# Routing tile by tile and the shared down products behind the first pair of expert blocks, in a two-layer mixer and mixture-of-experts kernel

## The diff under test

- Modulation vectors (three vectors for each stream) are no longer spread by TensorE and ScalarE: VectorE puts them in order, one DMA stores them to DRAM, another reads them back with every partition getting all of them, into `qkreg`.
- The router's products are turned: the router weights are the stationary operand and 128 tokens move; two column groups take even and odd slices, and a product with a constant matrix `fold` adds them and turns the result back. It is done tile by tile, between the output products and among the shared gate and up products.
- The experts are chosen tile by tile on VectorE. The weights of the last tile, and the first half of the shared hidden layer, stand later in its order. Half of the 12 one-hot operations of a tile become one wide operation.
- The shared gate and up products are cut at column `cut` into those of the first tiles and those of the rest.
- The shared down products, all tiles, stand behind the first expert turn, and TensorE waits there until they are read. The second turn's second expert uses the slot of the shared weights, which is loaded after them. The pairs swap slots: even turns use `qkreg` and `vreg`, odd turns the halves of `wreg`.
- The scratch of the routing moves from `hreg` and `tmp` to part of the constants, which is loaded anew at the start of layer 1. The first loads of layer 1 wait for the very last down products of layer 0.

```diff
+        ws_at = COFF["levels"][0]
+        ws = cst[:, ws_at:ws_at + 4096]
+        sm, rsc = ws[:, 0:320], ws[:, 320:1344]
+        OH_all, PR_tile, rTs = ws[:, 1344:2880], ws[:, 2880:3264], ws[:, 3264:3392]
...
+        eslot = [slot[i] for i in (2, 3, 0, 1)]
...
-                pe.wait_ge(sem(f"gained{l}"), 1)
-                for j in (GT1, SC2, SH2):
-                    for s in streams(l):
-                        broadcast(j, s, ("bc", l, j, s))
...
+                def router(t, pool="g"):
+                    taken(pe, ("t3", l, t, 0))
+                    taken(pe, ("t3", l, t, 1))
+                    b = bank_of(pe, ("rT", l, t), pool)
+                    for k in range(KO):
+                        last = mm(b[k % 2 * NE:k % 2 * NE + NE, 0:P], wr[:, l, k, :], mixT[:, k, t * P:(t + 1) * P],
+                                  start=(k < 2), stop=(k >= KO - 2))
+                    done(last, ("rT", l, t))
+                def router_back(t, pool="g"):
+                    taken(pe, ("rT", l, t))
+                    b = bank_of(pe, ("rt", l, t), pool)
+                    done(mm(b[:, 0:NE], rTs, const("fold"), start=True, stop=True), ("rt", l, t))
...
                     taken(pe, ("t2", l, t, 1))
-                    for half in range(2):
-                        b = bank_of(pe, ("m", l, half, t))
-                        for k in range(KO):
-                            last = mm(b[:, :], mixT[:, k, t * P:(t + 1) * P], w2[half][:, k, :], start=(k == 0), stop=(k == KO - 1))
-                        done(last, ("m", l, half, t))
+                    out_products(t, 0, 0, KO)
+                    if t >= 2:
+                        router(t - 2)
+                    out_products(t, 1, 0, 2)
+                    if t >= 2:
+                        router_back(t - 2)
+                    out_products(t, 1, 2, KO)
                     if t == 0:
                         mix_T(nt - 1)
                     else:
                         h2_T(t - 1)
-                rt = bank_of(pe, ("rt", l))
-                for t in range(nt):
-                    if t == nt - 1:
-                        h2_T(t)
-                    taken(pe, ("t3", l, t, 0))
-                    taken(pe, ("t3", l, t, 1))
-                    for k in range(KO):
-                        last = mm(rt[:, t * NE:(t + 1) * NE], mixT[:, k, t * P:(t + 1) * P], wr[:, l, k, :],
-                                  start=(k == 0), stop=(k == KO - 1))
-                done(last, ("rt", l))
...
-                shared_gate_up(0, 0)
-                shared_gate_up(0, 1)
+                for t in range(cut // P):
+                    taken(pe, ("t3", l, t, 0))
+                    taken(pe, ("t3", l, t, 1))
+                shared_gate_up(0, 0, 0, cut, 0, KO)
+                router(nt - 2, "t")
+                shared_gate_up(0, 1, 0, cut, 0, 4)
+                router_back(nt - 2, "t")
+                shared_gate_up(0, 1, 0, cut, 4, KO)
+                h2_T(nt - 1, "t")
+                shared_gate_up(1, 0, 0, cut, 0, 4)
+                router(nt - 1, "t")
+                shared_gate_up(1, 0, 0, cut, 4, 6)
+                router_back(nt - 1, "t")
+                shared_gate_up(1, 0, 0, cut, 6, KO)
+                shared_gate_up(1, 1, 0, cut, 0, KO)
...
-                pe.wait_ge(sem(f"masked{l}"), 1)
-                b = bank_of(pe, ("rank", l))
...
-                shared_gate_up(1, 0)
+                shared_gate_up(0, 0, cut, ntok, 0, 4)
...
-                shared_gate_up(1, 1)
+                shared_gate_up(0, 0, cut, ntok, 4, KO)
+                shared_gate_up(0, 1, cut, ntok, 0, KO)
...
+                shared_gate_up(1, 0, cut, ntok, 0, KO)
+                shared_gate_up(1, 1, cut, ntok, 0, KO)
                 wd = wsh[:, 4096:6144].rearrange("p (m n) -> p m n", m=2)
-                pe.wait_ge(sem(f"shared_h{l}"), 2)
-                for t in range(nt // 2):
-                    shared_down(t)
...
-                for t in range(nt // 2, nt):
-                    shared_down(t)
...
                 tokens_T(0, 0)
-                round_of(0)
+                turn_of(0, 0, 0)
+                pe.wait_ge(sem(f"shared_h{l}"), 2)
+                for t in range(nt):
+                    shared_down(t)
+                for t in range(nt):
+                    taken(pe, ("sd", l, t, 0))
+                    taken(pe, ("sd", l, t, 1))
+                turn_of(1, 1, 0)
                 with pe.Fori(1, ng) as g:
...
+            def vectors_wide(l):
+                sp.wait_ge(sem("modg_ready"), l + 1)
+                rows = bcd[l].rearrange("(v p k) -> p v k", p=P, k=KO)
+                sp.dma_start(rows, modg[:, :].rearrange("p (v k) -> p v k", k=KO)).then_inc(sem("bc_stored"), 16)
+                sp.wait_ge(sem("bc_stored"), 16 * (l + 1))
+                product(sp, ("ds", l, nt_of(l) - 1, 3, 1))
+                sp.dma_start(qkreg[:, :], bcd[l].partition_broadcast(P)).then_inc(sem("bc_loaded"), 16)
...
-                        sp.wait_ge(sem(f"down{l - 1}"), ng_before * 2 - 1)
+                        sp.wait_ge(sem(f"down{l - 1}"), ng_before * 2)
...
+                    if item == ("out", l, 1):
+                        vectors_wide(l)
                     if l and m == 1:
                         rows_back(l - 1)
+                        sp.dma_start(ws, consts[:, ws_at:ws_at + 4096]).then_inc(sem("levels_again"), 16)
...
                 product(sp, ("m", l, 1, nt - 1))
-                gates(0, 0)
-                downs(0, 0)
+                gates(2, 2)
+                downs(2, 2)
                 sp.wait_ge(sem(f"h2_{l}"), nt)
-                for j in (2, 3):
+                for j in (0, 1):
                     gates(j, j)
                     downs(j, j)
                 product(sp, ("sd", l, nt - 1, 1))
-                gates(1, 1)
-                downs(1, 1)
+                gates(3, 3)
+                downs(3, 3)
                 sp.wait_ge(sem(f"routed{l}"), 1)
...
+                def read_router(t):
+                    key = ("rT", l, t)
+                    copy(rTs, product(act, key)[:, 0:P], key)
+                    key = ("rt", l, t)
+                    copy(rsc[:, t * NE:(t + 1) * NE], product(act, key)[:, 0:NE], key, func=ACT.Sigmoid)
...
+                    if t:
+                        read_h2_T(t - 1)
                     act.wait_ge(sem(f"x_mid{l}"), t + 1)
                     root_mean_square(Xt[:, t, :], tmp[:, 2048:3072], 16 + 2 * t, f"rms3_{l}")
-                    if t:
-                        read_h2_T(t - 1)
...
+                def choose(t):
+                    taken(dve, ("rt", l, t))
+                    sel, sc8 = rsc[:, 512:576], rsc[:, 576:640]
+                    top = sc8.rearrange("p (n a) -> p n a", a=8)
...
+                    link(V.max(em, sc8))
+                    link(V.max_index(ei8[:, t * 8:(t + 1) * 8], em, sc8))
+                    link(V.tensor_copy(ef, ei8[:, t * 8:(t + 1) * 8]))
+                    link(TT(OH[:, t], row[:, 0:NE].unsqueeze(1).to_broadcast(full3),
+                            ef[:, 0:TOPK].unsqueeze(2).to_broadcast(full3), ALU.is_equal))
+                    total(msk[:, t], OH[:, t].rearrange("p k e -> p e k")).then_inc(sem(f"masked{l}"), 1)
+                def weigh(t):
+                    w = w6[:, t * TOPK:(t + 1) * TOPK]
+                    link(TT(PRt, OH[:, t], sig[:, t].unsqueeze(1).to_broadcast(full3), ALU.mult))
+                    link(total(w, PRt))
+                    link(total(sm[:, 4 + t:5 + t], w))
+                    link(V.reciprocal(sm[:, 8 + t:9 + t], sm[:, 4 + t:5 + t]))
+                    link(STT(w, w, ROUTED_SCALE, sm[:, 8 + t:9 + t].to_broadcast([P, TOPK]), ALU.mult, ALU.mult))
                 for t in range(nt):
                     s = 0 if t < 2 else 1
...
+                    if 0 < t < nt - 1 or nt == 2 == t + 1:
+                        choose(t - 1)
+                        weigh(t - 1)
+                if nt > 2:
+                    choose(nt - 2)
+                    weigh(nt - 2)
+                choose(nt - 1)
...
-                        TS(Lh[:, k, :], row[:, :], lo[:, i:i + 1], None, ALU.is_equal)
-                        last = TS(Hh[:, k, :], row[:, 0:npr], q6[:, i:i + 1], const("pair1")[:, i:i + 1], ALU.is_equal, ALU.mult)
-                    last.then_inc(sem(f"onehots{l}"), 1)
+                        TS(Lh[:, k, :], row[:, :], lo[:, i:i + 1], const("pair1")[:, i:i + 1], ALU.is_equal, ALU.mult)
+                    TT(Hh, row[:, 0:npr].unsqueeze(1).to_broadcast([P, TOPK, npr]),
+                       q6[:, t * TOPK:(t + 1) * TOPK].unsqueeze(2).to_broadcast([P, TOPK, npr]), ALU.is_equal)\
+                        .then_inc(sem(f"onehots{l}"), 1)
+                    if t == 0:
+                        shared_hidden(1)
```

(129 more changed lines are left out.)

127 lines of the change are left out of this document (56 added, 71 removed).

## The computation

```python
scores = jax.nn.sigmoid(t @ w_router)                    # t (N, 1024), w_router (1024, 64)
sel = scores + router_bias
grp = sel.reshape(n_tok, 8, 8)
grp_score = lax.top_k(grp, 2)[0].sum(-1)
_, g_idx = lax.top_k(grp_score, 4)                       # 4 of 8 groups stay
g_mask = jax.nn.one_hot(g_idx, 8).sum(-2) > 0
e_mask = jnp.repeat(g_mask, 8, axis=-1)
_, e_idx = lax.top_k(jnp.where(e_mask, sel, -jnp.inf), 6)
w = jnp.take_along_axis(scores, e_idx, axis=-1)
w = w / jnp.sum(w, axis=-1, keepdims=True) * 2.5
...
xb = t_pad[rows]                                         # the tokens of one expert, padded to a block
hb = jax.nn.silu(xb @ w_eg[e]) * (xb @ w_eu[e])          # (1024 -> 256)
y  = hb @ w_ed[e]                                        # (256 -> 1024)
...
shared = (jax.nn.silu(t @ w_sg) * (t @ w_su)) @ w_sd     # same sizes, every token
return shared + routed
```

## Baseline

| | |
|---|---|
| median of 3 runs | 2146.71 us (2145.95 to 2150.12) |
| the profiled execution | 2143.25 us, span 2141.4 us |
| TensorE matmul busy | 1771.7 us (83%) |
| VectorE / ScalarE / GpSimd busy | 500.4 / 455.6 / 185.3 us |
| expert weights on the queue of SyncE | 520.08 MB with all other loads, 61.2% of 16 engines |
| chain that ended last | PE 59%, DMA 25%, DVE 6%, issue 4%, ACT 4% |

### Profiler output for the unedited kernel

One profiled execution on the slowest core, in us unless ns is written; L12 is line 12 of the kernel. 1 busy time (PEld: TensorE's weight loads), 2 busy tenths in 40 slices (PEclk: granted clock), 3 DMA queues, 4 the chain that ended last, 5 costly groups with the idle time before them and its releaser, 6 DMA issues.

```text
span 2141.4 us, 23453 instructions
## 1 busy us (share of the span) xinstructions
PE 1771.7 (83%) x8328; PEld 890.5 (42%) x8328; DVE 500.4 (23%) x1112; ACT 455.6 (21%) x862; POOL 185.3 (9%) x310
## 2 busy tenths in 40 slices
PE   5999987889888998888787499968788878788783
PEld 2444653455433443333333255545533333333331
DVE  1001354534501110101001701364500000001014
ACT  2301233643111111111111411144211111111111
POOL 0000000000011111111111000000011111111110
PEclk9999988998999999999999699979889999999997
DMA  9212544806189999999996412100589999999963
GB/s 350 99 39 79 198 157 159 314 11 259 40 343 408 369 417 418 380 415 410 417 371 261 165 57 101 41 0 31 232 320 417 414 410 401 407 392 367 416 269 138
DMA packets 142362, 561.76 MB, mean 262 GB/s; under 512 B 23578, under 2 KB 24292, under 8 KB 107108
## 3 DMA queue, kind: packets, MB, share of 16 engines
q1 hardware_dynamic: 119828, 520.08, 61.2%
q0 software_dynamic: 22464, 40.94, 5.1%
q10 hardware_dynamic: 16, 0.00, 0.0%
HBM read 610.23 MB, written 41.94 MB: 305 GB/s over the span
## 4 chain that ended last, share of the span: by engine, by line
PE 59%; DMA 25%; DVE 6%; issue 4%; ACT 4%; SPq 2%; POOLq 0%; DVEq 0%; POOL 0%; ACTq 0%
DMA wreg<-in_w_exp_up 21%; PE bank L853 19%; PE bank L425 7%; PE bank L431 7%; PE bank L874 5%; PE bank L740 4%; PE bank L764 2%; DMA wreg<-in_w_mod 2%; PE bank L401 2%; SPq L989 2%; DVE areg L1811 1%; PE bank L841 1%; PE bank L839 1%; DMA wreg<-in_w_in 1%; PE bank L526 1%
## 5 line engine op out<-in xcount | busy, mean ns | idle before, releaser
L853 PE MATMUL bank<-wreg,hreg 128*64 128x512 f32 x1152 | 276.4, 635 | 62.0 <-DMA wreg<-in_w_exp_up 60.8
L853 PE MATMUL bank<-qkreg,hreg 128*64 128x512 f32 x576 | 277.8, 639 | 57.2 <-issue 57.2
L853 PE MATMUL bank<-vreg,hreg 128*64 128x512 f32 x576 | 278.3, 640 | 0.0
L853 PEld LDWEIGHTS bank<-wreg,hreg 128*64 128x64 f32 x1152 | 92.6, 147 | 242.5 <-issue 242.5
L1766 DVE TENSOR_TENSOR tmp<-tmp,bank 128x256 f32<-128x256 f32 x72 | 30.4, 422 | 669.4 <-ACT tmp L1300 669.4
L853 PEld LDWEIGHTS bank<-qkreg,hreg 128*64 128x64 f32 x576 | 82.5, 147 | 232.1 <-issue 232.1
L1300 ACT ACTIVATE tmp<-bank 128x256 f32<-128x256 f32 x72 | 27.7, 384 | 622.9 <-PE bank L853 622.9
L425 PE MATMUL bank<-hreg,wreg 128*128 128x512 f32 (+2 forms) x416 | 159.8, 543 | 0.0
L431 PE MATMUL bank<-wreg,hreg 128*128 128x512 f32 (+1 forms) x384 | 157.0, 568 | 1.6 <-DMA wreg<-in_w_in 1.6
L874 PE MATMUL bank<-wreg,tmp 128*64 128x512 f32 x576 | 131.5, 597 | 24.0 <-issue 22.7
L874 PE MATMUL bank<-qkreg,tmp 128*64 128x512 f32 x288 | 130.2, 595 | 24.5 <-issue 24.5
(11 more groups left out here) (260 smaller groups left out, 2063.4 us busy)
## 6 DMA issues: line engine op xcount, KB each, us to landing
wreg<-in_w_exp_gate SPq DMA_DIRECT2D x72, 1024.0 KB
wreg<-in_w_exp_up SPq DMA_DIRECT2D x72, 1024.0 KB
wreg<-in_w_exp_down SPq DMA_DIRECT2D x72, 1024.0 KB
wreg<-in_w_mod SPq DMA_DIRECT2D x22, 2048.0 KB, 9.1
qkreg<-in_w_exp_gate SPq DMA_DIRECT2D x36, 1024.0 KB
qkreg<-in_w_exp_up SPq DMA_DIRECT2D x36, 1024.0 KB
qkreg<-in_w_exp_down SPq DMA_DIRECT2D x36, 1024.0 KB
vreg<-in_w_exp_gate SPq DMA_DIRECT2D x36, 1024.0 KB
```

The lines of the kernel that those rows point to most:

```text
L853: last = mm(bank[2 + h][i * SLOTS:(i + 1) * SLOTS, :].rearrange("p (a n) -> p a n", a=2), xT[:, k, i * SLOTS:(i + 1) * SLOTS], w[i][:, :, ...
```

## Forecast, written ahead of the run

It took TensorE and a chain through VectorE to bound the routing, then the stream of expert weights. About +2 us in layer 0, +6 in layer 1 and +2 between layers summed to about 9 us slower: 2155 us, range 2134 to 2170.

## Measured

New time over old: 1.0056, so slower.

| | before | after |
|---|---|---|
| median | 2146.71 us, 5 runs (2145.95 to 2150.12) | 2157.3 us, 5 runs (2156.91 to 2166.4) |
| ratio to before | | 1.0056, 95% interval 1.0035 to 1.0077 |
| the profiled execution | 2143.25 us, span 2141.4 us | 2156.91 us, span 2155.1 us |

The changed kernel is slower by 10.6 us. The page's part on engines and its chain by engine say little of where that lies: TensorE has less to do than before, and yet the chain goes more through DMAs.

The account below looks back on a forecast made before the run.

Parts of the forecast that it names:

- +2 us in layer 0: Layer 0: about 25 us gained by routing and spreading, against the stream of weights starting some 27 us later; nets about +2.
- +6 in layer 1: Layer 1: about 15 us gained by routing and spreading, against the stream starting 21 us later; nets about +6.
- +2 at the boundary between the layers: Between the layers: first loads wait one turn more, beside the last scatter and ahead of the rows; about +2 us with constants.
- the down products hold back the weights: Behind the first turn: shared down products, about 14 us in layer 0 and 7 in layer 1, hold back the last slot.
- the start of the stream sets the time: Expert turns of both layers: what counts is when the stream of expert weights starts to run without a gap.
- the last slot: After the first turn: the slot held back by the shared down products; SyncE, issuing in order, issues no load behind it.
- some 25 of the forecast: Layer 0 before the first turn: 11.2 us of spreading removed and routing ended some 14 us earlier, together about 25 us.
- The gather of the first tokens: Ahead of the first turn: the gather, 8.5 us, and index work stand bare, no longer covered by down products and weight load.
- The routing was to gain 15 us: Layer 1 before the first turn: 7.0 us of spreading removed and routing ended some 8 us earlier, together about 15 us.
- The spreading of the vectors: Ahead of the routing: the spreading leaves the path, 11.2 us in layer 0 and 7.0 us in layer 1.
- a way to a faster time: Routing shrinks 10 us more per layer, and later turns bound by TensorE absorb the late stream: about 2134 us; faster 0.31.

## Looking back

### Why the prediction was right, with errors that cancelled in its sum

The prediction gave 2155 us, slower by about 9, from terms of +2 us in layer 0, +6 in layer 1 and +2 at the boundary between the layers (10 in all). Measured were 2157.3 us, slower by 10.6. By the stages of the profiles the three terms were -4.7, +4.8 and +11.0 us. The direction and the main cause were foreseen; that the total came so close is luck.

**The main cause.** The shared down products, moved behind the first expert turn, hold the slot of the second turn's weights, and the swap of slots that goes with it takes the head start from layer 1's first loads. With the down products and the slots put back, and all else of the change kept, the kernel took 2130.7 us, 17 us less than before (ratio 0.9914), instead of 10.6 more. With only the down products put back and the slots left swapped it took 2133.9 us. So the routing part of the change is a gain of about 17 us (19.7 by the profiles, counted from the end of layer 0's attention), and the other part costs about 27 us by the medians (30.8 by the profiles, counted in the same way).

**Right: the down products hold back the weights.** The forecast said that SyncE, which issues in order, has nothing more under way until the down products are done, and that this takes back what the routing gains. The traces show it. From the start of the first turn to the end of the down products the DMAs are nearly idle in the changed kernel (mean busy share 0.12, in both layers). In layer 0 the first turn starts 28.4 us earlier after the end of attention than before, then come 13.95 us of down products and 6.96 us of weight load, and at the third turn 3.6 us of the gain are left (1.1 and 0.6 us in the profiles of two other kernels whose layer 0 is the same). In layer 1 the first turn starts 9.1 us earlier and the third 7.7 us later. With the down products ahead, the first to the third turn took 28.5 and 27.7 us, as before (28.0 and 28.2), against 52.9 and 45.0 us in the changed kernel.

**Wrong: that the start of the stream sets the time.** The forecast measured everything by when the load of the last slot is issued, and put this 27 us later than before in layer 0 and 21 us later in layer 1, counted from the end of the placement. It came 34.7 and 29.9 us later (41.6 against 6.9 us, and 33.4 against 3.5 us): behind the placement came 12.2 us up to the first turn, 15.5 us of that turn and 13.95 us of down products, and 11.5, 14.8 and 7.1 us in layer 1. Less the shorter routing, the load was issued 10.7 us later than before in layer 0 and 24.9 us later in layer 1, and yet the third turn came 3.6 us earlier and 7.7 us later. The reason is in the order of the slots. Before, the held slot belonged to the first turn, and from the issue of its load to the third turn it took 37.7 and 40.3 us. Now it belongs to the second turn, and this took 23.4 and 23.1 us. So in each layer the cost was counted too low and a relief of 14 to 17 us was left out.

**Mis-sized: layer 0.** Forecast +2 us, measured -4.7 (-28.4 + 24.8 - 1.1); the profiles of two other kernels with the same layer 0 give -2.3 and -1.9. From the end of attention to the end of the placement 137.9 us became 113.9, 24 us less, against some 25 of the forecast. But some 8 us of this are not the routing's: the first piece of the shared down products stood in this stretch and is gone from it. With the down products put back the stretch took 121.7 us, so the routing itself, with the spreading, gained 16 us. The gather of the first tokens, put at the 8.5 us that it took in layer 1 before, took 4.47 us, with no weight load beside it. With the down products put back and the old slots, it runs beside a load again and takes 8.48 us in layer 1.

**Mis-sized: layer 1.** Forecast +6 us, measured +4.8. The routing was to gain 15 us and gained 5 by the end of the placement (316.3 us from the input products before, 311.3 after). The spreading of the vectors, 7.0 us, was taken out in full, and only about 2.5 us came of it: the first output products took 16.91 us, where they had taken 13.75 us behind the spreading, and waited another 1.35 us for the turned tile, which the spreading had covered. The granted clock was 0.50 to 0.54 over the first 6 us of these products. Before, that low clock had fallen into the spreading (0.52 over its first 3.5 us), and the products ran at 1.00. Behind the output products TensorE then waited until 1511.3 us for the shared weights, which the router, first in the old order, didn't need; the router's first product came only 1.4 us earlier in its stage than before. The last 2.9 us, by which the later turns were shorter, are within what this stage scatters.

**The step that failed: the boundary.** It stood in the sum with +2 us and measured +11.0, the largest miss of the three terms. The forecast saw that layer 1's first loads wait one turn more and collide with the last scatter and the rows, but priced this at 2 us together with the constants. Before, two loads of 3 MB were issued at the start of the last turn, 13 us earlier against it than now, when the DMAs had nothing else to do. The views of the DMAs show it, as the mean busy share in tenths, in slices of 2.5 us from 7.4 us ahead of the last turn of layer 0: the kernel before, then the changed one.

```profile
DMA  0004999999369999999588955930000000000000
```

```profile
DMA  0000000029999999999989947988579960000000
```

In these 100 us 19 MB come in before and 21 MB after, 2 MB of them the constants, at about 400 GB/s where the DMAs are busy throughout. When 6 MB of them start a turn later, the scatter takes 7.53 us (4.52 before) and the rows 13.95 us (6.29 before), and layer 1's products start 11 us later against the last turn. The swap, with its later wait, does this by itself: two kernels that differ in nothing else show 83.0 and 93.8 us. Putting the rows ahead of the weights shortened both DMAs to 3.24 and 6.23 us and yet the kernel took 2157.8 us, since the products then waited 14.36 us for the weights. The reload of the constants, 2 MB at the start of layer 1, is not the cause: a second reload left the stage at 93.8 us, and with the down products and the slots put back the stage is 83.0 us although the constants are reloaded.

The Trainium skill, "DMA: Bandwidth & Descriptors", section "Queues, rings and completion order", says that each of the 16 DMA engines takes turns between the queues that have work, and consumes one queue's descriptors in their order. By the first rule the scatter, which is on GpSimd's queue, is slowed by loads under way on SyncE's, and the trace agrees (7.53 against 4.52 us). By the second the rows, behind the weights on the same queue, wait for them, and the kernel with the rows ahead agrees (6.23 against 13.95 us).

The forecast named a way to a faster time, in which later turns absorb the late stream. What was absorbed was absorbed ahead of the third turn, by the relief above; from the third to the last turn the layers took 525.3 and 498.1 us, before 526.4 and 501.0, and gave back little or nothing.

What stays open: the net price of the swap. The boundary shows 10.7 us, the profiles from the end of attention 8.9, the timed medians 3.3 with overlapping intervals. Of the 8.9 us, 2.7 lie between the third and the last turn of layer 1, which scatters by as much between kernels that are the same there. That the removed wait at the first turn gives some back was seen in layer 0 (4 us) but not in layer 1. Open too is which piece of the routing part earns the 17 us: the vectors by DMA, the turned router, the choice tile by tile and the parted gate and up products were never run apart.

### What to carry to other kernels

When work is moved behind the first step of a loop, ask which buffer it still holds, which step needs that buffer, and what the queue that issues in order has behind it. Here 14 us of products in layer 0 cost 9 us ahead of the loop, since other waits ran beside them, and 24 us inside it (the stages up to the first turn and from there to the third, with the slots swapped in both kernels). A change of which buffer is used last can move the loads of the next stage by a whole step; look at what the DMAs do in the last step before (here: nothing, so the head start was free). And a gain read at the start of a stage is no gain until the event that bounds the stage, here the third turn and with it the fifth, has moved with it.

### What the runs showed of the hardware

- The indirect gather that releases the first turn took 4.0 to 4.5 us where the DMAs moved 52 to 98 GB/s in that stretch (both layers of the changed kernel and of the two experiments that kept its order of products and slots, and layer 0 with the down products ahead and the slots swapped), and 8.5 to 8.6 us where they moved 335 to 339 GB/s (layer 1 before, and layer 1 of both kernels with the down products ahead).
- The end of layer 0's attention came between 434.8 and 446.2 us in the profiles of the changed kernel and the four experiments, which are the same program up to there. In the first 80 us of the two latest, TensorE's granted clock was lower: 0.73 to 0.76 from 20 to 60 us, against 0.83 to 0.91 in the others. The kernel before spread over 16 us in 18 runs. A single profile can't judge a difference of less than that by its span. The stages judge finer, down to some 3 us: those of the same code differed by 2.9 us (126.1 to 129.0, up to the first turn of layer 0) and 2.6 us (498.1 to 500.7, later turns of layer 1).
- Taking work off TensorE ahead of a stretch of products didn't shorten the path by that work. In layer 1 TensorE was busy for less than half of the 11 us ahead of the spreading or of the products that took its place (5.2 of 11.5 us before, 4.6 of 10.9 after), and whatever came next ran in part at the lower of the two clocks: the first 3.5 us of the spreading before (granted clock 0.52), the first 6 us of the output products after (0.50 to 0.54). So these products took 16.91 us, where behind the spreading they had taken 13.75 us at a granted clock of 1.00. All five kernels without the spreading show this, with 16.85 to 16.91 us.
